# Fusing the U and N products of an RWKV chunk-doubling loop into one matmul

**Trace summary.** The page is one execution under the profiler, slowest core; times in us unless marked ns, Lnnn a source line. Parts: engine busy times, 40 slices in busy tenths (PEclk is TensorE's granted clock), DMA queues, the critical chain, the costliest instruction groups (busy, mean ns, idle before and its releaser), DMA issues.

```text
span 16425.3 us, 179288 instructions; the slowest of 8 cores (16373.9 to 16425.3 us)
## 1 busy us (share of the span) xinstructions
PE 10956.5 (67%) x66272; PEld 8676.4 (53%) x66272; DVE 4916.8 (30%) x8932; ACT 3181.3 (19%) x5891; POOL 1251.3 (8%) x1248
## 2 busy tenths in 40 slices
PE   8577777764567777774466777677636577777664
PEld 8266666642256666653212666666322267666642
DVE  1422222233433223233421222333342122223333
ACT  0122222212122221212112222221111222222211
POOL 0000001010100001010000000110000000011100
PEclk9655555565655555565655555555755555555575
DMA  4000000010100000010100000000100000000010
GB/s 146 29 1 1 1 1 1 1 46 9 51 1 1 1 1 1 1 45 9 49 23 1 1 1 1 1 1 1 47 27 23 1 1 1 1 1 1 1 47 21
DMA packets 47353, 246.60 MB, mean 15 GB/s; under 512 B 8348, under 2 KB 14172, under 8 KB 22440
## 3 DMA queue, kind: packets, MB, share of 16 engines
q1 hardware_dynamic: 40104, 214.15, 3.7%
q0 software_dynamic: 6400, 20.98, 0.4%
HBM read 214.14 MB, written 20.97 MB: 14 GB/s over the span
## 4 chain that ended last, share of the span: by engine, by line
PE 64%; DVE 17%; ACT 10%; issue 6%; DMA 1%; DVEq 1%; POOL 1%; ACTq 0%; SPq 0%; POOLq 0%
PE P L185 61%; ACT L203 5%; PE P L189 4%; DVE zs L192 2%; ACT pexp L203 1%; DVE rec L212 1%; DVE ST L192 1%; DVE gS L192 1%; DVE Us L192 1%; DVE ysum L192 1%; DVE gosum L192 1%; DVE KBt L192 1%; DVEq L81 1%; DVE KBT L206 1%; DVE yst L209 1%
## 5 line engine op out<-in xcount | busy, mean ns | idle before, releaser
L203 ACT ACT_TABLE_LOAD x750 | 962.2, 1283 | 3677.1 <-PE P L185 2340.8
L192 DVE TENSOR_TENSOR Us<-Us,P 64x256 f32<-64x256 f32 (+1 forms) x1664 | 721.6, 434 | 3046.1 <-PE P L185 3046.1
L185 PE MATMUL P<-AR,KBt 64*64 64x128 f32 x4096 | 1088.8, 418 | 493.2 <-DVE AR L192 474.2
L185 PE MATMUL P<-Us,Am 64*64 64x64 f32 x10240 | 1347.7, 311 | 0.3
L185 PEld LDWEIGHTS P<-Us,Am 64*64 64x64 f32 x10240 | 1235.1, 222 | 11.7 <-issue 1.3
L185 PE MATMUL P<-Am,Nm 64*64 64x64 f32 x8192 | 1083.1, 311 | 0.0
L185 PEld LDWEIGHTS P<-AR,KBt 64*64 64x64 f32 x4096 | 763.5, 222 | 567.9 <-issue 567.9
L185 PEld LDWEIGHTS P<-Am,Nm 64*64 64x64 f32 x8192 | 993.0, 223 | 0.0
L203 ACT ACTIVATE Am<-P 64x256 f32<-64x256 f32 x1280 | 483.6, 378 | 2060.8 <-PE P L185 2060.8
L185 PE MATMUL P<-Us,Gm 64*64 64x64 f32 x4096 | 705.0, 312 | 205.1 <-DVE Us L192 205.1
L185 PE MATMUL P<-al,a2aug_sb 65*128 65x64 f32 x1536 | 357.6, 423 | 687.3 <-DVE al L206 687.3
(11 more groups left out here) (212 smaller groups left out, 17104.4 us busy)
## 6 DMA issues: line engine op xcount, KB each, us to landing
wst<-evw SPq DMA_DIRECT2D x56, 1024.0 KB, 5.0
wst<-odw SPq DMA_DIRECT2D x52, 1024.0 KB, 5.0
mwst<-modw SPq DMA_DIRECT2D x48, 1024.0 KB, 5.5
wst<-evo SPq DMA_DIRECT2D x16, 1024.0 KB, 5.6
wst<-odo SPq DMA_DIRECT2D x16, 1024.0 KB, 6.8
xin<-xg SPq DMA_DIRECT2D x16, 512.0 KB, 3.6
yg<-yout POOLq DMA_DIRECT2D x16, 512.0 KB, 2.9
ngf<-gS POOLq DMA_DIRECT2D x8, 512.0 KB, 3.4
```

The source lines that it names most:

```text
L185: return self.op("pe", R, W, lambda e: e.matmul(out, lhsT, rhs, start=start, stop=stop), pe_acc=True)
L192: return self.op(e, R, W, lambda g: g.tensor_tensor(out=out, in0=in0, in1=in1, op=op))
L203: return self.op("act", R, W, lambda g: g.activation(out=out, in_=in_, func=func, **kw))
```

**Timings so far.**

| what | value |
|---|---|
| time, median of 2 runs | 16511.69 us (16474.13 to 16549.24) |
| the profiled execution's own time | 16426.61 us |
| its span on the slowest core | 16425.3 us |
| PE (TensorE matmul) busy | 10956.5 us, 67% |
| PEld (weight loads) busy | 8676.4 us, 53% |
| DVE (VectorE) busy | 4916.8 us, 30% |
| ACT (ScalarE) busy | 3181.3 us, 19% |
| POOL (GpSimd) busy | 1251.3 us, 8% |
| chain that ended last | PE 64%, DVE 17%, ACT 10%, issue 6%, rest 3% |
| PEclk, 40 slices of the span, tenths of full speed | 9655555565655555565655555555655555555575 |

**Reference program.**

```python
def rwkv7_scan(r, w, k, v, kk, a, s0):
    def step(s, inp):
        r_t, w_t, k_t, v_t, kk_t, a_t = inp
        sa = jnp.einsum('bhvk,bhk->bhv', s, -kk_t)
        s = (s * w_t[:, :, None, :] + sa[..., None] * (kk_t * a_t)[:, :, None, :]
             + v_t[..., None] * k_t[:, :, None, :])
        return s, jnp.einsum('bhvk,bhk->bhv', s, r_t)
...
    s, ys = lax.scan(step, s0, xs)
    return jnp.swapaxes(ys, 0, 1), s
```

**Change tried.** A and N no longer have buffers apart: U and N of a head lie side by side in one tile `UN` (64 x 8 heads x {U, N} x 64), so that in steps 0 to 3 one matmul of A against the 128 columns {U, N} gives A U and the next N. `Nmi` is copied into `UN` by GpSimd before the loop, and U is copied out into a contiguous tile `Uc` by VectorE behind it. The two calls of `pull` in the loop go as well.

```diff
-                        k.act(Us[0][:], p2[0:64, :], AF.Copy, [bB[b2]], [Bn["Us0_0"], Bn["Us0_1"]])
-                        k.tt(Us[0][:], Us[0][:], p2b[0:64, :], ALU.add, [Bn["Us0_0"], Bn["Us0_1"], bB[b2b]], [Bn["Us0_0"], Bn["Us0_1"]])
+                        k.act(UN[0][:, :, 0, :], p2[0:64, :].rearrange("p (h t) -> p h t", h=8), AF.Copy, [bB[b2]], [Bn["UN0_0"], Bn["UN0_1"]])
+                        k.tt(UN[0][:, :, 0, :], UN[0][:, :, 0, :], p2b[0:64, :].rearrange("p (h t) -> p h t", h=8), ALU.add, [Bn["UN0_0"], Bn["UN0_1"], bB[b2b]], [Bn["UN0_0"], Bn["UN0_1"]])
+                        k.cp(UN[0][:, :, 1, :], NmiP[p][:], [Bn["Nmi%d" % p]], [Bn["UN0_0"], Bn["UN0_1"]], e="pool")
...
                                 for h in hs:
-                                    k.mm(p2[0:64, h * 64:(h + 1) * 64], Acur(h), Us[ui][:, h * 64:(h + 1) * 64], [bA, bU], [bp2])
+                                    hh = h - 4 * hf
+                                    if jn < 4:
+                                        k.mm(p2[0:64, hh * 128:(hh + 1) * 128], Acur(h), UN[ui][:, h, :, :].rearrange("p a t -> p (a t)"), [bA, bU], [bp2])
+                                    else:
+                                        k.mm(p2[0:64, hh * 128:hh * 128 + 64], Acur(h), UN[ui][:, h, 0, :], [bA, bU], [bp2])
                                 if jn < 5:
                                     p3 = bank(NB[1][hf]); bp3 = bB[NB[1][hf]]
                                     for h in hs:
-                                        k.mm(p3[0:64, h * 64:(h + 1) * 64], Ncur(h), Acur(h), [bN, bA], [bp3])
+                                        k.mm(p3[0:64, h * 64:(h + 1) * 64], UN[ui][:, h, 1, :], Acur(h), [bU, bA], [bp3])
+                                evacs.append((hf, bU, bU2, bA2))
+                            for (hf, bU, bU2, bA2) in evacs:
+                                pv = bank(NB[0][hf])[0:64, :].rearrange("p (h a t) -> p h a t", h=4, a=2)
+                                k.tt(UN[1 - ui][:, 4 * hf:4 * hf + 4, 0, :], UN[ui][:, 4 * hf:4 * hf + 4, 0, :], pv[:, :, 0, :], ALU.add,
+                                     [bU, bB[NB[0][hf]]], [bU2])
+                                if jn < 5:
+                                    k.act(Am[1 - ai][:, 4 * hf:4 * hf + 4, :].rearrange("p h t -> p (h t)"), bank(NB[1][hf])[0:64, hf * 256:hf * 256 + 256],
+                                          AF.Copy, [bB[NB[1][hf]]], [bA2])
                                     if jn < 4:
-                                        p4_ = bank(NB[2][hf]); bp4 = bB[NB[2][hf]]
-                                        for h in hs:
-                                            k.mm(p4_[0:64, h * 64:(h + 1) * 64], Acur(h), Ncur(h), [bA, bN], [bp4])
...
+                                        k.act(UN[1 - ui][:, 4 * hf:4 * hf + 4, 1, :], pv[:, :, 1, :], AF.Copy, [bB[NB[0][hf]]], [bU2])
...
-                        U = Us[ui]; bU = Bn["Us%d_0" % ui]; bUb = Bn["Us%d_1" % ui]
+                        k.cp(Uc[:].rearrange("p (h t) -> p h t", h=8), UN[ui][:, :, 0, :], [Bn["UN%d_0" % ui], Bn["UN%d_1" % ui]], [Bn["Uc"]])
+                        U = Uc; bU = Bn["Uc"]; bUb = Bn["Uc"]
```

More of the change, by code:

```diff
@@ L612, in even_layer @@
                     tmp4 = f("tmp4", [128, 4, C]); tmp5 = f("tmp5", [128, 4, C])
-                    Bn = {n_: Buf(n_) for n_ in ["zs", "zt1", "ala0", "ala1", "twa0", "twa1", "av0", "av1", "kkr", "ksq", "kk", "kd0", "kd1", "tmp4", "tmp5", "Ls", "gam", "gamp", "ginv", "AR", "KBt", "Gm1", "Gm2", "Nm0", "Nm1", "Am0", "Am1", "Vt", "Us0", "Us1", "KBT", "ysum", "ysq", "yst", "bon", "obt", "tmp6"] + ["%s%d_%d" % (x, a_, b_) for x in ["Am", "Nm", "Us"] for a_ in range(2) for b_ in range(2)] + [x + str(p_) for p_ in range(2) for x in ["zs", "AR", "KBt", "Vt", "Gm1", "Gm2", "Nmi", "gl", "kd0_", "kd1_"]]}
+                    Bn = {n_: Buf(n_) for n_ in ["zs", "zt1", "ala0", "ala1", "twa0", "twa1", "av0", "av1", "kkr", "ksq", "kk", "kd0", "kd1", "tmp4", "tmp5", "Ls", "gam", "gamp", "ginv", "AR", "KBt", "Gm1", "Gm2", "Nm0", "Nm1", "Am0", "Am1", "Vt", "Us0", "Us1", "KBT", "ysum", "ysq", "yst", "bon", "obt", "tmp6", "Uc"] + ["%s%d_%d" % (x, a_, b_) for x in ["Am", "Nm", "Us", "UN"] for a_ in range(2) for b_ in range(2)] + [x + str(p_) for p_ in range(2) for x in ["zs", "AR", "KBt", "Vt", "Gm1", "Gm2", "Nmi", "gl", "kd0_", "kd1_"]]}
                     ARP = [f("AR", [128, 4, 2, C]) for p_ in range(2)]; KBtP = [f("KBt", [128, 4, 2, C]) for p_ in range(2)]
-                    Gm1P = [f("Gm1", [64, 8, 128]) for p_ in range(2)]; Gm2P = [f("Gm2", [64, 8, 128]) for p_ in range(2)]; Nm = [f("Nm", [64, 8, 64]) for i in range(2)]
+                    Gm1P = [f("Gm1", [64, 8, 128]) for p_ in range(2)]; Gm2P = [f("Gm2", [64, 8, 128]) for p_ in range(2)]; Nm = None
                     NmiP = [f("Nmi", [64, 8, 64]) for p_ in range(2)]; glP = [f("gl", [128, 4, 1]) for p_ in range(2)]; tmp6 = f("tmp6", [128, 4, C])
                     Am = [f("Am", [64, 8, 64]) for i in range(2)]
-                    VtP = [f("Vt", [64, 512]) for p_ in range(2)]; Us = [f("Us", [64, 512]) for i in range(2)]
+                    VtP = [f("Vt", [64, 512]) for p_ in range(2)]; UN = [f("UN", [64, 8, 2, 64]) for i in range(2)]; Uc = f("Uc", [64, 512])
                     KBT = f("KBT", [64, 4, 2, 128])
@@ L754, in stageB @@
                                  [Bn["Gm1%d" % p], Bn["Vt%d" % p]], [bB[b2b]])
-                        k.act(Us[0][:], p2[0:64, :], AF.Copy, [bB[b2]], [Bn["Us0_0"], Bn["Us0_1"]])
-                        k.tt(Us[0][:], Us[0][:], p2b[0:64, :], ALU.add, [Bn["Us0_0"], Bn["Us0_1"], bB[b2b]], [Bn["Us0_0"], Bn["Us0_1"]])
+                        k.act(UN[0][:, :, 0, :], p2[0:64, :].rearrange("p (h t) -> p h t", h=8), AF.Copy, [bB[b2]], [Bn["UN0_0"], Bn["UN0_1"]])
+                        k.tt(UN[0][:, :, 0, :], UN[0][:, :, 0, :], p2b[0:64, :].rearrange("p (h t) -> p h t", h=8), ALU.add, [Bn["UN0_0"], Bn["UN0_1"], bB[b2b]], [Bn["UN0_0"], Bn["UN0_1"]])
+                        k.cp(UN[0][:, :, 1, :], NmiP[p][:], [Bn["Nmi%d" % p]], [Bn["UN0_0"], Bn["UN0_1"]], e="pool")
                         ui = 0; ai = 0
-                        NB = [[0, 1], [2, 3], [5, 6]]
+                        NB = [[0, 1], [2, 3]]
                         for jn in range(6):
-                            pull()
                             evacs = []
@@ L764, in stageB @@
                                 bA = Bn["Am%d_%d" % (ai, hf)] if jn else Bn["Gm2%d" % p]
-                                bN = Bn["Nm%d_%d" % (ai, hf)] if jn else Bn["Nmi%d" % p]
-                                bA2 = Bn["Am%d_%d" % (1 - ai, hf)]; bN2 = Bn["Nm%d_%d" % (1 - ai, hf)]
+                                bA2 = Bn["Am%d_%d" % (1 - ai, hf)]
                                 Acur = (lambda h, ai=ai: Am[ai][:, h, :]) if jn else (lambda h: Gm2P[p][:, h, 0:64])
-                                Ncur = (lambda h, ai=ai: Nm[ai][:, h, :]) if jn else (lambda h: NmiP[p][:, h, :])
-                                bU = Bn["Us%d_%d" % (ui, hf)]; bU2 = Bn["Us%d_%d" % (1 - ui, hf)]
-                                cs = slice(hf * 256, hf * 256 + 256)
+                                bU = Bn["UN%d_%d" % (ui, hf)]; bU2 = Bn["UN%d_%d" % (1 - ui, hf)]
                                 p2 = bank(NB[0][hf]); bp2 = bB[NB[0][hf]]
                                 for h in hs:
-                                    k.mm(p2[0:64, h * 64:(h + 1) * 64], Acur(h), Us[ui][:, h * 64:(h + 1) * 64], [bA, bU], [bp2])
+                                    hh = h - 4 * hf
[3 more added lines that the diff above has]
+                                        k.mm(p2[0:64, hh * 128:hh * 128 + 64], Acur(h), UN[ui][:, h, 0, :], [bA, bU], [bp2])
                                 if jn < 5:
@@ L776, in stageB @@
                                     for h in hs:
-                                        k.mm(p3[0:64, h * 64:(h + 1) * 64], Ncur(h), Acur(h), [bN, bA], [bp3])
-                                    if jn < 4:
-                                        p4_ = bank(NB[2][hf]); bp4 = bB[NB[2][hf]]
-                                        for h in hs:
-                                            k.mm(p4_[0:64, h * 64:(h + 1) * 64], Acur(h), Ncur(h), [bA, bN], [bp4])
[L782 to L788, removed]
+                                        k.mm(p3[0:64, h * 64:(h + 1) * 64], UN[ui][:, h, 1, :], Acur(h), [bU, bA], [bp3])
[7 more added lines that the diff above has]
+                                          AF.Copy, [bB[NB[1][hf]]], [bA2])
+                                    if jn < 4:
+                                        k.act(UN[1 - ui][:, 4 * hf:4 * hf + 4, 1, :], pv[:, :, 1, :], AF.Copy, [bB[NB[0][hf]]], [bU2])
                             ui = 1 - ui
```

**Forecast.** TensorE was taken to bound the doubling loop, whose 26.8 us would stay; copies adding 0.75 us before and 0.65 us behind it make 1.4 us in 128 units, 180 us, giving 16,690 us, 8 times in 10 between 16,570 and 16,800.

**Effect.** The kernel now needs 0.9% more time.

| | before | after |
|---|---|---|
| median, us | 16433.30 (10 runs) | 16586.46 (11 runs) |
| range, us | 16387.99 to 16549.24 | 16559.38 to 16638.84 |
| ratio to before | | 1.009, 95% interval 1.0069 to 1.011 |
| profiled execution, slowest core, us | 16425.3 | 16604.7 |
| PE records | 66272 | 58080 |

The kernel is slower by 0.9%, some 150 us. The profile has 8192 fewer matmul records, two for each of the 4096 float32 matmuls that the fusion did away with, and yet TensorE is as busy as before. Its idle time (span less busy) is 5468.8 us before and 5629.9 us after, 161 us more.

What follows compares the result with a forecast made beforehand.

Steps and rivals of the forecast that it cites:

- TensorE bounds the doubling loop, and a float32 matmul is paid by its columns: Doubling loop: TensorE has no gap but the last 0.66 us; 64 columns cost 0.21 us, 128 cost 0.43; 26.8 us stay.
- Weight loads are hidden: Doubling loop: twice the columns cost twice the time, so weight loads add none and a fused matmul has nothing to save.
- The evacuations stay off the path although N now waits for the addition to U: Doubling loop: addition and N's evacuation together take under 1.5 us, while TensorE has 2.56 us of work on the other half.
- GpSimd's copy adds 0.75 us before the loop: Before the loop: GpSimd's copy of N follows the addition to U; 0.5 to 0.7 us, 0.75 with the hand-over.
- VectorE's copy of U adds 0.65 us behind it: Behind the loop: the copy comes between last addition and TensorE; likely 0.4 to 0.7 us, 0.65 with the hand-over.
- The sum: 1.4 us per unit, 180 us: Both copies on TensorE's path: 1.4 us in each of 128 units, 180 us, or 1.1% slower.
- The way to the other side, a fixed cost of 0.1 us per vanished matmul: Each of 32 vanished matmuls per unit hides some 0.1 us: 440 us back over 128 units, ending at about 16,250 us.

**Why the prediction was right.**

The prediction was a loss of 1.1%, 180 us; the kernel lost 0.9% (interval 0.7 to 1.1), about 150 us. **The main cause is the two new copies that lie on the path of TensorE: together they add 161 us of waiting, and without them the kernel takes the time of before (ratio 0.9987, interval 0.9969 to 1.0006).** The fusion itself is worth nothing that can be measured.

The forecast time, 16,690 us, is 104 us above the measured 16,586, and the measured time is just 16 us above the lower end of the range, 16,570. Most of that is not the mechanism: 78 us are the starting point, a median of two executions (16511.69 us) where ten give 16433.30. The change that was forecast, 180 us, is 27 us from the 153 between the two medians.

- *TensorE bounds the doubling loop, and a float32 matmul is paid by its columns.* Right. Before, four matmuls of 64 columns began 0.85 us before the next group and two of 128 also 0.85 us; after, four of 128 take 1.70 us and the half still 2.56. With each fused matmul made as two of 64 again, and both copies kept, the ratio was 1.0098 beside 1.009 fused. With the columns for N left out and the number of matmuls kept, the loop shrank from 27.17 to 20.35 us and the kernel by about 850 us. One reading was loose: the prediction saw no gap in the loop's timeline but the last 0.66 us, but the second half of step 5 starts late in every unit, by 0.15 us (16 records last 2.06 us where 1.91 is the length without a gap), and by 0.33 us in that one. It does so fused and unfused, and nothing in the sum rests on it.
- *Weight loads are hidden.* Right: the unfused form with both copies makes twice the weight loads for these products in steps 0 to 3, and its steps 0 and 1 last 10.27 us like the fused ones. Over all 128 units its loops, without the wait behind them, sum to 3326.5 us, the fused ones to 3325.5. The Trainium skill, "TensorE: Matmul & The Clock Gate", section "Back-to-back issue gap", gives a gap of columns / 1.2 ns at the lower clock, and "FP8 and Floating Point Precision", section "TensorE Precision Notes", counts four passes for true float32. Together they make 213 ns for 64 columns, an estimate from these pages; the trace agrees with 0.85 us for four.
- *The evacuations stay off the path although N now waits for the addition to U.* Right. Without the copies but with that coupling the kernel took 16414 us, the time of before. ScalarE's copy of N followed its copy of A with 0.0 us of idle time in the whole run: the addition had ended by then. In the unit shown the copy of N ended 1.57 us before TensorE used it.
- *GpSimd's copy adds 0.75 us before the loop.* Right: 0.74 (the wait grew from 0.93 to 1.67 us). It was sized from a cast of 2048 columns in 1.89 us, as 0.5 to 0.7 us with a hand-over on top; the copy takes 0.60. The copy lies there only because it and the addition write one buffer name: `Nmi` was ready 5.4 us before the copy began.
- *VectorE's copy of U adds 0.65 us behind it.* The mechanism is right, the size was a little high: 0.53 us (0.66 to 1.19 at TensorE). The row at hand was a copy of 512 columns from PSUM in 683 ns; this one goes from SBUF to SBUF and takes 419 ns although both sides have the same 512 float32 columns. The Trainium skill, "VectorE: DVE Perf Modes", section "Why PSUM operands drop a tier", states that a float32 copy with a PSUM operand does not reach the doubled rate that one within SBUF does; the 683 and 419 ns agree with that.
- *The sum: 1.4 us per unit, 180 us.* The waits say 0.74 + 0.53 = 1.27 us, or 161 to 163 us. TensorE's whole idle time rose by the same 161 us (5468.8 to 5629.9), by 67 us with VectorE's copy alone, and not at all with neither. The rest of the gap to the measured 148 us is smaller than the interval (113 to 181 us); TensorE's busy time outside the loops, which no edit touches, differs by more than that from core to core (in the unfused form TensorE is busy from 10,918 us on one core to 11,000 on another), so a gap of that size can't be put down to a cause.
- *The way to the other side, a fixed cost of 0.1 us per vanished matmul.* It isn't there: it would have made the unfused form with copies slower than the fused one by 410 us, and the two medians are 2 us apart. The prediction's own sum for it was off: 32 matmuls x 128 units x 0.1 us are 410 us and not 440, and the end some 16,280 us and not 16,250.

**What to carry to other kernels.**

Before fusing matmuls, compare starts at both widths in the trace: where twice the columns take twice the time and TensorE has no gaps, fewer and wider matmuls save nothing, and only columns left out would. Then count what the fused layout asks for at its edges, since a copy of half a microsecond at the head and at the tail of a serial chain, 128 times over, is the whole bill. Let the producer write into the fused tile and the consumer read it with a stride; that took both copies away here for nothing, and left a kernel that is neither faster nor slower than the one without the fusion. Where a copy has to stay, look at what it waits for: GpSimd's waited 5 us with its source ready, for the name of a buffer whose other columns were being written. Under a name of its own it could have run beside the product that TensorE was making; no run here tests that. And where an effect of 1% is to be put down to waits, compare the engine's idle time (span less busy) beside the medians: here it moved by 161, 67 and -8 us with the copies, where the cores of one kernel differ by 27 us in it at most, and by up to some 80 us in the time that TensorE is busy with the same work.

**What the runs showed beside that.**

GpSimd's new copy made a VectorE instruction of another stage faster. The product `kk` of stage A takes 660 ns by the mean before, and 425 after; groups of VectorE of the kernel before and of the kernel after:

```profile
L192 DVE TENSOR_TENSOR kk<-kkr,ksq 128x256 f32<-128x256 f32 x128 | 84.5, 660 | 13.3
```

```profile
L192 DVE TENSOR_TENSOR kk<-kkr,ksq 128x256 f32<-128x256 f32 x128 | 54.5, 425 | 14.4 <-DVE ksq L212 1.4
```

The timelines of VectorE and GpSimd in the kernel before show why:

```profile
5087.72 0.76 DVE L192 TENSOR_TENSOR kk<-kkr,ksq 128x256 f32<-128x256 f32 x1
```

```profile
5087.48 0.72 POOL L192 TENSOR_TENSOR tmp<-kd 128x256 f32<-128x256 f32 x1 [0.20 <-POOL kd L192]
```

`kk` reads two tiles of SBUF and starts while GpSimd works on SBUF; GpSimd ends at 5088.20, and `kk` ends 0.28 us after that. Two more units of the kernel before, each with the line of VectorE and then that of GpSimd:

```profile
5260.57 0.61 DVE L192 TENSOR_TENSOR kk<-kkr,ksq 128x256 f32<-128x256 f32 x1
...
5259.22 1.68 POOL L192 TENSOR_TENSOR zt<-zraw 128x896 f32<-128x896 bf16 x1
```

```profile
4914.61 0.42 DVE L192 TENSOR_TENSOR kk<-kkr,ksq 128x256 f32<-128x256 f32 x1
...
4914.65 0.96 POOL L192 TENSOR_TENSOR tmp<-kd 128x256 f32<-128x256 f32 x1
```

In the first, GpSimd's instruction ends at 5260.90 and `kk` at 5261.18, 0.28 us later again. In the second `kk` came first by 0.04 us: it keeps its 0.42 us (0.425), and GpSimd's instruction takes 0.96 us instead of 0.72. The 128 units of this core sort themselves so without exception. In 115 of them a GpSimd instruction was running when `kk` began, and `kk` ended 0.28 to 0.30 us behind it, whether it took 0.43 or 0.82 us; in 8 none ran, and in 5 one began just after `kk`, and in these 13 `kk` took 0.43 us. So whichever comes second waits for the end of the first, and `kk`, which takes 0.43 us alone, has 0.28 left to do by then.

In the kernel after, GpSimd's queue holds those operations back behind the new copy, they run during the doubling loop, and `kk` takes 0.42 to 0.43 us in every unit. The mean is 425 ns in all kernels with GpSimd's copy, and 659 to 661 ns in those without it. The Trainium skill, "SBUF — State Buffer", section "SBUF: two separate sides", tells of a port pair that VectorE and GpSimd share and lock for a whole instruction; the trace agrees, in both directions, with the 0.28 us by which `kk` outlasts GpSimd's instruction and the 0.96 us that GpSimd takes behind `kk`. The 30 us that VectorE won (84.5 to 54.5) bought nothing: its next instruction waits for ScalarE's `gam`, 809.0 us in all before and 837.5 after.
